# Whole rows of the expert gate and up weights, with four banks accumulating and scatter and gather moved behind the gate products

**Profiler page.** One profiled execution on the slowest core, in us unless ns is written; L12 is line 12 of the kernel. 1 busy time (PEld: TensorE's weight loads), 2 busy tenths in 40 slices (PEclk: granted clock), 3 DMA queues, 4 the chain that ended last, 5 costly groups with the idle time before them and its releaser, 6 DMA issues.

```text
span 1496.2 us, 13556 instructions
## 1 busy us (share of the span) xinstructions
PE 1289.7 (86%) x5527; PEld 581.9 (39%) x5527; DVE 343.5 (23%) x691; ACT 189.3 (13%) x371; POOL 38.2 (3%) x56
## 2 busy tenths in 40 slices
PE   6999999999985988977988898798789889879884
PEld 2444454467453334332433433243243343324331
DVE  5423401845334002001200210210020020002005
ACT  2410010123231001000100100010010001001002
POOL 1000010000000000000000000000000000000001
PEclk9999999999996999999999999999999999999998
DMA  8633323163134999999999999999999999999992
GB/s 311 256 112 113 114 112 113 59 223 109 63 127 155 370 395 394 393 395 394 393 396 396 391 396 394 393 396 393 396 393 393 394 396 393 394 396 393 394 396 94
DMA packets 183933, 455.72 MB, mean 305 GB/s; under 512 B 6292, under 2 KB 6392, under 8 KB 180578
## 3 DMA queue, kind: packets, MB, share of 16 engines
q1 hardware_dynamic: 183442, 455.18, 80.9%
q0 software_dynamic: 288, 0.06, 0.0%
q10 hardware_dynamic: 176, 0.09, 0.0%
HBM read 453.22 MB, written 2.10 MB: 304 GB/s over the span
## 4 chain that ended last, share of the span: by engine, by line
PE 81%; issue 7%; DVE 6%; ACT 4%; DMA 0%; DVEq 0%; SPq 0%; ACTq 0%
PE B L970 29%; PE B L984 16%; PE B L628 6%; PE B L942 5%; PE B L1008 4%; PE B L847 4%; PE B L714 3%; ACT moe L1210 2%; PE B L971 2%; PE B L779 2%; DVE moe L1671 2%; PE B L672 2%; PE B L539 1%; PE B L578 1%; PE B L820 1%
## 5 line engine op out<-in xcount | busy, mean ns | idle before, releaser
L970 PE MATMUL B<-ring,moe 128*64 128x512 f32 x1008 | 458.8, 611 | 40.4 <-issue 40.3
L971 PE MATMUL B<-ring,moe 128*64 128x512 f32 x1024 | 466.3, 611 | 0.0
L984 PE MATMUL B<-ring,moe 128*64 128x512 f32 x1024 | 233.9, 597 | 77.8 <-DVE moe L1671 77.8
L970 PEld LDWEIGHTS B<-ring,moe 128*64 128x64 f32 x1008 | 139.5, 141 | 321.1 <-issue 320.1
L1664 DVE TENSOR_TENSOR moe<-moe,B 64x512 f32<-64x512 f32 x64 | 44.3, 692 | 732.8 <-ACT moe L1210 732.8
L984 PEld LDWEIGHTS B<-ring,moe 128*64 128x64 f32 x1024 | 81.0, 136 | 189.6 <-issue 189.6
L971 PEld LDWEIGHTS B<-ring,moe 128*64 128x64 f32 x1024 | 141.8, 141 | 0.0
L1210 ACT ACTIVATE moe<-B 64x512 f32<-64x512 f32 x64 | 37.6, 588 | 660.6 <-PE B L971 660.6
L628 PE MATMUL B<-ring 128*128 128x512 f32 x192 | 85.6, 605 | 0.0
L942 PE MATMUL B<-moe,xl 128*128 128x128 f32 x512 | 67.4, 299 | 19.3 <-DVE moe L1653 19.3
L942 PEld LDWEIGHTS B<-moe,xl 128*128 128x128 f32 x512 | 65.9, 214 | 25.2 <-DVE moe L1653 22.5
(11 more groups left out here) (289 smaller groups left out, 885.9 us busy)
## 6 DMA issues: line engine op xcount, KB each, us to landing
ring<-in_w_exp_up SPq DMA_DIRECT2D x64, 2048.0 KB, 22.1
ring<-in_w_exp_down SPq DMA_DIRECT2D x64, 2048.0 KB, 19.3
ring<-in_w_exp_gate SPq DMA_DIRECT2D x63, 2048.0 KB, 19.4
ring<-in_w_mod SPq DMA_DIRECT2D x12, 2048.0 KB, 7.5
ring<-in_w_in SPq DMA_DIRECT2D x6, 2048.0 KB, 7.9
ring<-in_w_out SPq DMA_DIRECT2D x2, 2048.0 KB, 7.9
xl<-in_x SPq DMA_DIRECT2D x1, 2048.0 KB, 21.4
ring<-in_pos SPq DMA_DIRECT2D x1, 2048.0 KB, 25.9
```

The source lines that it names most:

```text
L970: mm(B[st % 2][0:CAP, :], lhs, wg[:, k, :], start=(k == 0), stop=(k == KD - 1))
L971: x = mm(B[st % 2][CAP:P, :], lhs, wu[:, k, :], start=(k == 0), stop=(k == KD - 1))
L984: x = mm(B[4 + e2][CAP * half:CAP * (half + 1), :], hdt[:, st % 2, k * CAP:(k + 1) * CAP], wd[:, k, half * CH:(half + 1) * CH], start=(q = ...
```

**Starting point.**

| what | value |
|---|---|
| time, median of 3 | 1498.12 us |
| span of the profiled execution | 1496.2 us, of 13556 instructions |
| TensorE busy over the span | 1289.7 us (86%) |
| VectorE, ScalarE, GpSimd busy | 343.5, 189.3, 38.2 us |
| bytes moved | 455.72 MB in 183933 packets |
| packets shorter than 2 KB, than 8 KB | 6392, 180578 |
| rate in most slices from about 490 us to the end | 393 to 396 GB/s |
| chain that ended last | TensorE 81%, issue 7%, VectorE 6%, ScalarE 4% |

**Computes.**

```python
def ec_moe(h, w_router, w_gate, w_up, w_down):
    B, L, D = h.shape                      # 1, 512, 1024
    cap = CAP_FACTOR * L // N_EXPERTS      # 64
    aff = jax.nn.softmax((h @ w_router).astype(jnp.float32), axis=-1)
    g, idx = lax.top_k(jnp.swapaxes(aff, 1, 2), cap)
    xs = jax.vmap(lambda hb, ib: hb[ib])(h, idx)
    a = jnp.einsum('becd,edf->becf', xs, w_gate)
    u = jnp.einsum('becd,edf->becf', xs, w_up)
    ye = jnp.einsum('becf,efd->becd', jax.nn.silu(a) * u, w_down) * g[..., None].astype(h.dtype)
    return jax.vmap(lambda ib, yb: jnp.zeros((L, D), yb.dtype).at[ib.reshape(-1)].add(yb.reshape(-1, D)))(idx, ye)
```

**Modification.** Gate and up tiles become 256 whole rows of 8 KB instead of 1024 pieces of 2 KB. A tile now holds a quarter of the contracted width for all 2048 columns, so four banks (0 to 3) accumulate the four column chunks over the four tiles of an expert, and the hidden values of an expert exist only after its last gate and up tiles. In odd banks gate and up swap halves, so that a hidden tile of two chunks fills all 128 partitions and is turned in four steps instead of eight. The tiles come as eight gate and up, then four down, for each expert. The scatter of the pair before stands behind the gate products of a pair's first expert, the gather of the pair after behind those of its second.

```diff
-        TILES = [("g", 0), ("u", 0), ("g", 1), ("u", 1), ("d", 0)]
-        for q in range(2, 8):
-            TILES += [("g", q), ("u", q), ("d", q - 1)]
-        TILES += [("d", 7)]
+        TILES = []
+        for e2 in range(2):
+            for q in range(4):
+                TILES += [("g", 4 * e2 + q), ("u", 4 * e2 + q)]
+            TILES += [("d", 4 * e2 + q) for q in range(4)]
...
-                    src = w[0, bass.ds(ex, 1), :, q * CH:(q + 1) * CH]
+                    src = w[0, bass.ds(ex, 1), q * 2 * P:(q + 1) * 2 * P, :]
                     src = src.rearrange("o (k p) n -> p (o k) n", p=P)
-                    dst = dst.rearrange("p (k n) -> p k n", k=KD)
+                    dst = dst.rearrange("p (k n) -> p k n", k=2)
...
-                    for k in range(KD):
...
-                        mm(B[st % 2][0:CAP, :], lhs, wg[:, k, :], start=(k == 0), stop=(k == KD - 1))
-                        x = mm(B[st % 2][CAP:P, :], lhs, wu[:, k, :], start=(k == 0), stop=(k == KD - 1))
...
+                        for k in range(2):
+                            lhs = xst[:, 2 * q + k, CAP * e2:CAP * (e2 + 1)]
+                            for n in range(4):
+                                cols = slice(n * CH, (n + 1) * CH)
+                                flags = dict(start=(q == 0 and k == 0), stop=(q == 3 and k == 1))
+                                gate, up = (B[n][0:CAP, :], B[n][CAP:P, :]) if n % 2 == 0 else (B[n][CAP:P, :], B[n][0:CAP, :])
+                                mm(gate, lhs, wg[:, k, cols], **flags)
+                                x = mm(up, lhs, wu[:, k, cols], **flags)
...
+                gate_up(0)
+                if first:
+                    turn(0, 0)
+                else:
+                    scatter(jm, range(0, 6))
+                    turn(0, 0)
+                    scatter(jm, range(6, 8))
+                turn(0, 1)
+                down(0)
+
+                gate_up(1)
...
+                if not last:
...
+                    gather_half(jm, 1)
+                pe.wait_ge(S["a_pwt"], jm + 2)
+                turn(1, 0)
+                if not last:
+                    gather_half(jm, 0)
+                turn(1, 1)
+                down(1)
...
+            gather_half(-1, 1)
+            gather_half(-1, 0)
+            expert_pair(-1, True, False)
+            with pe.Fori(0, NPAIR - 2) as jm:
+                expert_pair(jm, False, False)
+            expert_pair(NPAIR - 2, False, True)
+            scatter(NPAIR - 1, range(2 * NLT))
```

More of the change, by code:

```diff
@@ L225, in block_kernel @@
         hid = moe[:, 2048:3072].rearrange("p (b n) -> p b n", b=2)
[L226 to L229, removed]
+        hdt = moe[:, 3072:4096].rearrange("p (b n) -> p b n", b=2)
+        ye = moe[:, 4096:5120]
+        psel = moe[:, 5120:5632].rearrange("p (c n) -> p c n", c=NLT)
+        pw = fr[:, 2048:2560].rearrange("p (c n) -> p c n", c=NLT)
         pwt = moe[:, 5632:6144].rearrange("p (c n) -> p c n", c=NLT)
@@ L270, in block_kernel @@
                  "a_e", "a_n2", "a_sq", "a_yt", "a_sy", "a_sdy", "a_ss2", "a_h2", "a_exp", "a_xs", "a_sil",
-                 "a_pwt", "a_ye", "a_fsd", "g_ms", "g_zero", "g_kw", "g_sel", "g_cp"]
+                 "a_pwt", "a_ye", "a_hdt", "a_fsd", "g_ms", "g_zero", "g_kw", "g_sel", "g_cp"]
         S = {n: sem(n) for n in names}
@@ L453, in _, with combination @@
                     n += 1
-            pool.wait_ge(S["v_hn"], NLT)
-            g.memset(hid[0:CAP, :, :], 0.0).then_inc(S["g_ms"], 1)
-            def combination(j):
+            def combination(j, first):
                 pool.wait_ge(S["v_sel"], 4 * j + 1)
@@ L463, in combination @@
                 pool.wait_ge(S["v_sel"], 4 * j + 3)
+                if not first:
+                    pool.wait_ge(S["p_pwt"], j)
                 for e2 in range(2):
@@ L469, in _ @@
             pool.wait_ge(S["v_slot"], 2)
-            combination(0)
-            pool.wait_ge(S["p_gu"], 4)
+            combination(0, True)
+            pool.wait_ge(S["p_dn"], 1)
             g.memset(yacc[:, :], 0.0).then_inc(S["g_ms"], 1)
             with pool.Fori(1, NPAIR) as j:
-                combination(j)
+                combination(j, False)
             pool.wait_ge(S["a_y0"], 1)
@@ L931, in _, with gather_half, expert_pair @@
             pe.wait_ge(S["v_slot"], 2)
[L933 to L944, removed]
+            def gather_half(j, g):
+                for k in range(4):
+                    for c in range(NLT):
+                        dk = 4 * g + k
+                        x = mm(B[6 + g][:, k * P:(k + 1) * P], x3[:, c, dk * P:(dk + 1) * P], psel[:, c, :],
+                               start=(c == 0), stop=(c == NLT - 1))
+                x.then_inc(S["p_xs"], 1)
+            def expert_pair(jm, first, last):
                 def ring_tile(kind, st):
@@ L950, in ring_tile @@
                         return yacc[:, :]
-                    count = NTI // NSLOT * j + i // NSLOT + 1
+                    count = NTI // NSLOT * jm + NTI // NSLOT + i // NSLOT + 1
                     if i % NSLOT == 0 and not (first and i == 0):
@@ L956, in ring_tile @@
                     return slot(SLOT_OF[i % NSLOT])
[L958 to L965, removed]
-                    for k in range(KD):
-                        if st == 0 and k == 4:
-                            pe.wait_ge(S["a_xs"], 4 * j + 4)
-                        lhs = xst[:, k, CAP * e2:CAP * (e2 + 1)]
-                        mm(B[st % 2][0:CAP, :], lhs, wg[:, k, :], start=(k == 0), stop=(k == KD - 1))
-                        x = mm(B[st % 2][CAP:P, :], lhs, wu[:, k, :], start=(k == 0), stop=(k == KD - 1))
-                    x.then_inc(S["p_gu"], 1)
@@ L974, in down, with gate_up @@
-                def down(st):
-                    e2, q = divmod(st, 4)
-                    pe.wait_ge(S["v_hid"], 8 * j + st + 1)
+                def gate_up(e2):
+                    for q in range(4):
+                        wg = ring_tile("g", 4 * e2 + q).rearrange("p (k n) -> p k n", k=2)
+                        wu = ring_tile("u", 4 * e2 + q).rearrange("p (k n) -> p k n", k=2)
+                        if e2 == 0 and q == 0:
+                            pe.wait_ge(S["v_xs"], 4 * jm + 8)
+                        if e2 == 0 and q == 2:
+                            pe.wait_ge(S["a_xs"], 4 * jm + 8)
+                        for k in range(2):
[6 more added lines that the diff above has]
+                                x = mm(up, lhs, wu[:, k, cols], **flags)
+                        x.then_inc(S["p_gu"], 1)
@@ L977, in down, with turn @@
+                def turn(e2, m):
+                    pe.wait_ge(S["v_hid"], 8 * jm + 8 + 4 * e2 + 2 * m + 2)
+                    b = 3 if m else 4
                     for k in range(4):
-                        x = tr(B[2 + st % 2][:, k * P:(k + 1) * P], hid[:, st % 2, k * P:(k + 1) * P], idn)
+                        x = tr(B[b][:, k * P:(k + 1) * P], hid[:, m, k * P:(k + 1) * P], idn)
                     x.then_inc(S["p_ht"], 1)
-                    wd = ring_tile("d", st).rearrange("p (k n) -> p k n", k=4)
@@ L981, in down @@
[L981 to L987, removed]
-                gate_up(0)
+                def down(e2):
+                    turned = S["v_hdt" if e2 else "a_hdt"]
+                    for q in range(4):
+                        if q % 2 == 0:
+                            pe.wait_ge(turned, 2 * jm + 2 + q // 2 + 1)
+                        if q == 0 and not (first and e2 == 0):
+                            pe.wait_ge(S["a_ye"], 4 * jm + 4 + 2 * e2)
+                        wd = ring_tile("d", 4 * e2 + q).rearrange("p (k n) -> p k n", k=4)
+                        at = 0 if q % 2 else CAP
+                        for k in range(4):
+                            for half in range(2):
+                                x = mm(B[5][CAP * half:CAP * (half + 1), :],
+                                       hdt[:, q // 2, k * P + at:k * P + at + CAP],
+                                       wd[:, k, half * CH:(half + 1) * CH],
+                                       start=(q == 0 and k == 0), stop=(q == 3 and k == 3))
+                        x.then_inc(S["p_dn"], 1)
@@ L990, in expert_pair @@
+                gate_up(0)
+                if first:
[6 more added lines that the diff above has]
+                down(0)
                 gate_up(1)
-                pe.wait_ge(S["g_sel"], 2 * j + 2)
+                pe.wait_ge(S["g_sel"], 2 * jm + 4)
                 for c in range(NLT):
-                    x = tr(B[6][:, c * P:(c + 1) * P], pw[:, c, :], idn)
+                    x = tr(B[4][:, c * P:(c + 1) * P], pw[:, c, :], idn)
@@ L995, in expert_pair @@
                 x.then_inc(S["p_pwt"], 1)
[L996 to L1004, removed]
+                if not last:
+                    pe.wait_ge(S["v_sel"], 4 * jm + 12)
+                    if not first:
+                        pe.wait_ge(S["v_yacc"], 8 * jm + 8)
```

(88 more changed lines are left out.)

**Outcome.** Faster: a run takes 3.5% less time than it did.

The changed kernel takes 1445.58 us (median of 4 runs, 1444.07 to 1446.53) against 1497.93 us for the kernel before in the same session: 52 us less, a ratio of 0.9652 with a 95% interval of 0.964 to 0.9663. The profiled execution has a span of 1443.1 us.

The account below looks back on a forecast made before the run. Weight transfers were taken to bound the expert stage; 35 us less, or 51 by another reading, and some 3 us more at the end were summed to about 1462 us, range 1438 to 1500.

Parts of the forecast that it names:

- What bounds the stage: Expert stage: weight transfers set the pace, engines busy at 1.04 and 394 GB/s, TensorE busy 100.37 of 120 us.
- The rate: Gate and up loads: with a fixed cost per row, 8 KB rows run at about 411 GB/s, the mix at 409.
- 35 us less: Expert stage: about 969 us at 394 GB/s become 934 at 409, by rates read from slices of 6.5 us.
- 3 us more: End of the kernel: the last down tiles now come in a row, which adds some 3 us.
- 51 us less: Expert stage: alternative saving if 0.4 us per tile holds for 128 tiles, from modulation loads (7.5 us) against output loads (7.9).
- TensorE off the path: Expert stage: TensorE loses 16 of 32 turns per expert pair, off the path.
- The way to slower: Gate and up products: swapped halves break the overlap, 64 pairs per expert pair cost 0.43 us more each; 1578 us; slower 0.14.

**Why the prediction was right.**

The main cause is the length of the pieces in the weight transfers: gate and up rows of 8 KB move at about 422 GB/s where pieces of 2 KB move at about 387, which lifts the stage from 394 to 418 GB/s, and the transfer engines are busy through the whole stage before and after. Two runs show it from both sides. The old order of work with only the gate and up tiles loaded as whole rows (its products then meet other weights than they should, but the amount of work is the same) took 1445.6 us, like the whole change (1445.6); the new order with the rows cut into pieces of 2 KB took 1499.3 us, like the kernel before (1498.0). That kernel moved each tile in two transfers, which cost nothing by themselves: with two transfers and whole rows it took 1443.5 us.

- **What bounds the stage.** The prediction said that the transfers do, from a busy share of 1.04 at 394 GB/s beside a TensorE with idle time. That held: where the rate was put back to 395 GB/s, the time came back to 1499.3 us, with the new order of work in place.
- **The rate.** It said that a fixed cost per row explains why the 4 KB down tiles run faster than the 2 KB gate and up tiles, and that 8 KB rows would gain again half as much. This mechanism held, and closely. From the runs, 2 KB pieces move at about 387 GB/s, 4 KB at about 410, 8 KB at 422 (the first and last from long stretches of gate and up tiles, the second from four down tiles in a row); on one of 16 engines that is 84.7, 159.8 and 310.6 ns for a piece (bytes over a sixteenth of the rate). From 2 to 4 KB it grows by 75.1 ns, from 4 to 8 KB by 150.8, twice that: a straight line of 75.3 ns for each 2 KB, with about 9.4 ns left over for each piece (an estimate from these three rates). The new order with all expert weights in pieces of 8 KB, down rows too, ran at 422 GB/s and took 1437.2 us.
- **The size, which was off.** The predicted 1462 us was 16 us too much. It is not the sum of any one set of the prediction's terms: 35 us less and 3 us more gives 1466, 51 us less gives 1450, and 1462 lies between. The step that failed is the reading of the rates in slices of 6.5 us: 404, 400 and 403 GB/s for the down tiles, 385 to 393 for the others. A 2 MB tile takes about 5.1 us at 410 GB/s, so every such slice with a peak held some of the slower neighbours. In slices of 3 us the down tiles of the kernel before show 401 to 413 and the others mostly 384 to 391; four down tiles in a row, in the changed kernel, show 407 to 412. With 387 and 410 the same rule gives 422 for 8 KB instead of 411, and 418 for the mix instead of 409; over 969 us that is 56 us instead of 35. The other reading, 51 us from 0.4 us less between issue and landing for a tile of 8 KB rows, was nearer: 2.097 MB take 5.42 us at 387 and 4.97 us at 422 GB/s, 0.45 us for each of 128 tiles, or 58 us. That it came so near is partly luck: it compared the loads of two weights, 7.5 against 7.9 us, and the same loads, not touched by the change, land in 7.6 and 7.7 us in the changed kernel, so that the 0.4 us would have been 0.1 there.
- **The end.** It added 3 us for four down tiles in a row at the end. That did not come: from the end of the weight transfers to the end of the program it is 33.7 us before and 32.5 us after, by the trace (transfers end at about 1462.5 and 1410.6 us).
- **TensorE off the path.** It said that fewer turns and waits per pair lie off the path. That held, and it is where the larger part of the edit went: TensorE's waits for VectorE and ScalarE fell from 101 to 11 us over the stage, and its waits for tiles rose from 39 to 101 us. In the old order with long rows the wait for tiles was only 5.8 us, so the old chain was just short enough. The estimate made ahead of that run, that this chain would need some 3 us more per pair than the transfers and end at about 1455 us, was 10 us too high: it counted as work the products at half the granted clock right after long waits for a tile, some 2.6 us a pair (an estimate), and most of these went with the waits.
- **The way to slower.** It said that swapping the column halves from bank to bank might break the overlap of gate and up products. That did not come: 15 steps took 6.50 us, 0.43 us each, as before, although the two no longer start side by side. The price put on it, 1578 us, was too high by its own terms: 64 times 0.43 us is 27.5 us a pair, so TensorE would need some 134.5 us where a pair took 128, and eight pairs with 6.5 us more on top of 1498 end at about 1550 us.

On the limit behind these rates: the Trainium skill, "DMA: Bandwidth & Descriptors", section "Where 436 GB/s comes from", gives 435 GB/s for the path into SBUF. The line through the three measured lengths agrees: 2048 bytes in 75.3 ns on each of 16 engines is 435 GB/s (an estimate, as the line is). The same section says that for loads from memory a limit of about 358 GB/s binds instead, which it works out as half of what two cores share; here one core moved 418 and 422 GB/s over the stage, so this measurement lies above that figure.

**What to carry to other kernels.**

Where the transfers are busy throughout, look at the contiguous length of each piece before reordering any work: here the loads alone were worth all 52 us, and the products had to be arranged anew only because a tile of whole rows holds all columns. Read rates by kind of transfer in slices shorter than one transfer, and best where several of a kind follow each other; two lengths then give a third by a straight line. An order that frees an engine off the path should be counted as room and not as time: here it was worth nothing at 418 GB/s, and whether the old order could have followed the transfers at 422 GB/s, as the new one did (1437 us), was not run. Time lost to waiting can also hide in the work: products at half the granted clock after a wait are part of the wait's price and not of the chain.

**What the runs showed of the hardware.**

- The rate of queued transfers of 2 MB grew with the length of a piece up to 8 KB, the longest tried: 387 GB/s at 2 KB, 410 at 4 KB and 422 at 8 KB, with about 9.4 ns per piece and engine (an estimate from the three).
- Neighbourhood in memory does not help: four pieces of 2 KB cut from one row of 8 KB run at 384 to 390 GB/s, like pieces from far rows (384 to 391).
- Splitting each 2 MB transfer in two cost nothing (1443.5 us against 1445.6).
- After a wait of 3.27 us for a tile TensorE's granted clock was 0.50 (1.2 GHz), and gate products followed each other by 0.86 to 0.88 us instead of 0.43.
- Two products on different column halves keep overlapping when the order of the halves changes from one pair to the next (0.43 us a step in both orders).
